# The output projection of the first block: the two panels of its first two pairs multiplied in alternation

**Profile.** One profiled execution on the slowest core, in us unless ns is written; L12 is line 12 of the kernel. 1 busy time (PEld: TensorE's weight loads), 2 busy tenths in 40 slices (PEclk: granted clock), 3 DMA queues, 4 the chain that ended last, 5 costly groups with the idle time before them and its releaser, 6 DMA issues.

```text
span 3439.6 us, 42270 instructions
## 1 busy us (share of the span) xinstructions
PE 3350.8 (97%) x15606; PEld 2748.9 (80%) x15606; DVE 1958.2 (57%) x2680; ACT 1336.1 (39%) x1896; POOL 216.9 (6%) x174
## 2 busy tenths in 40 slices
PE   7999999999999999999999999999999999999999
PEld 5878777888888888877778888888888777888887
DVE  4677766564446544578754544464446985454444
ACT  4455434432224332445644322342224565442223
POOL 1000000000000000026100000000000550000000
PEclk9999999999999999999999999999999999999999
DMA  4333332233333333322221333333333222123332
GB/s 130 99 86 86 98 92 89 87 113 98 98 98 90 94 98 98 92 86 78 82 80 56 97 98 98 89 107 95 96 89 94 86 86 74 62 85 95 93 95 86
DMA packets 426827, 314.26 MB, mean 91 GB/s; under 512 B 17512, under 2 KB 423456, under 8 KB 426672
## 3 DMA queue, kind: packets, MB, share of 16 engines
q1 hardware_dynamic: 422880, 302.13, 29.3%
q0 software_dynamic: 2896, 8.49, 0.8%
q10 hardware_dynamic: 896, 1.54, 0.1%
HBM read 309.99 MB, written 2.13 MB: 91 GB/s over the span
## 4 chain that ended last, share of the span: by engine, by line
PE 87%; DVE 8%; ACT 2%; issue 2%; DMA 0%; ACTq 0%; DVEq 0%
PE G L722 76%; PE G L888 2%; DVE w_lo L1978 1%; PE G L869 1%; DVE arena L1827 1%; ACT w_hi L1246 1%; DVE small L1826 1%; PE B L711 1%; PE G L661 1%; PE B L640 1%; PE B L612 1%; PE G L907 1%; PE G L922 1%; PE B L572 0%; PE B L989 0%
## 5 line engine op out<-in xcount | busy, mean ns | idle before, releaser
L1246 ACT ACTIVATE w_hi<-raw 128x1024 fp32r<-128x1024 f32 x579 | 613.6, 1060 | 1470.2 <-PE G L722 1411.8
L1978 DVE TENSOR_TENSOR w_lo<-raw,w_hi 128x1024 fp32r<-128x1024 f32 x580 | 718.8, 1239 | 673.7 <-ACT w_hi L1246 671.1
L722 PE MATMUL G<-y_hi,w_hi 128*128 128x512 f32 x2320 | 915.3, 395 | 9.1 <-DVE w_lo L1978 8.3
L722 PE MATMUL G<-y_hi,w_lo 128*128 128x512 f32 x2320 | 903.5, 389 | 0.0
L722 PE MATMUL G<-y_lo,w_hi 128*128 128x512 f32 x2320 | 903.0, 389 | 0.0
L722 PE MATMUL G<-xn_hi,w_hi 128*128 128x512 f32 x1808 | 710.6, 393 | 9.5 <-DVE w_lo L1978 5.0
L722 PE MATMUL G<-xn_hi,w_lo 128*128 128x512 f32 x1808 | 704.1, 389 | 0.0
L722 PE MATMUL G<-xn_lo,w_hi 128*128 128x512 f32 x1808 | 703.8, 389 | 0.0
L722 PEld LDWEIGHTS G<-y_hi,w_hi 128*128 128x128 f32 x2320 | 435.5, 188 | 111.4 <-issue 16.5
L722 PEld LDWEIGHTS G<-y_lo,w_hi 128*128 128x128 f32 x2320 | 435.6, 188 | 93.3 <-issue 4.6
L722 PEld LDWEIGHTS G<-y_hi,w_lo 128*128 128x128 f32 x2320 | 435.4, 188 | 91.2
(11 more groups left out here) (431 smaller groups left out, 3116.4 us busy)
## 6 DMA issues: line engine op xcount, KB each, us to landing
raw<-in_w_in SPq DMA_DIRECT2D x128, 512.0 KB, 4.4
raw<-in_ffn_w_gate SPq DMA_DIRECT2D x88, 512.0 KB, 4.0
raw<-in_ffn_w_up SPq DMA_DIRECT2D x88, 512.0 KB, 5.2
raw<-in_ffn_w_down SPq DMA_DIRECT2D x64, 512.0 KB, 4.3
raw<-in_w_mlp_up SPq DMA_DIRECT2D x32, 512.0 KB, 4.6
raw<-in_w_mlp_down SPq DMA_DIRECT2D x32, 512.0 KB, 4.3
raw<-in_xa_wkv SPq DMA_DIRECT2D x32, 512.0 KB, 4.5
raw<-in_w_out SPq DMA_DIRECT2D x24, 512.0 KB, 4.3
```

The costliest lines, as they stand in the source:

```text
L722: m = pe.matmul(bank[:, 0:n], a[:, k, kt, :], b[:, kt * S:kt * S + n], start=(kt == tiles[0] and t == 0), stop=(kt == tiles[-1] and t == 2))
L1246: act.activation(w_hi[:, k], raw[:, 1 - q, :, k * P:(k + 1) * P], ACT.Copy).then_inc(s_whi, 1)
L1978: dve.tensor_tensor(w_lo[:, k], raw[:, 1 - q, :, k * P:(k + 1) * P], w_hi[:, k].bitcast(F32), ALU.subtract)\
```

**Old kernel.**

| | us |
|---|---|
| median of 3 runs | 3443.09 |
| lowest and highest run | 3441.97 and 3445.67 |
| span of the profiled execution, first to last instruction | 3439.6 |
| TensorE busy in the span | 3350.8 (97%) |
| VectorE busy | 1958.2 (57%) |
| ScalarE busy | 1336.1 (39%) |
| GpSimd busy | 216.9 (6%) |

**Task.**

```python
merged = (gates[:, :, 0] * jnp.einsum('bse,ed->bsd', ya, w_branch_a[l])
          + gates[:, :, 1] * jnp.einsum('bse,ed->bsd', yb, w_branch_b[l])
          + gates[:, :, 2] * jnp.einsum('bse,ed->bsd', yc, w_branch_c[l]))
h = h + jnp.einsum('bsd,de->bse', merged, w_out[l])     # the product that is touched
hn = rms_norm(h, norm_mlp_g[l])
up = jax.nn.relu(jnp.einsum('bsd,df->bsf', hn, w_mlp_up[l]))
h = h + jnp.einsum('bsf,fd->bsd', up * up, w_mlp_down[l])
```

**Modification.** For the first two pairs of `wo`, `pair` is replaced by a new function `both_panels`, which takes the contraction's tile as the outer loop and both panels inside it. For pair 0 the order in a tile is hi*hi of panel 0, hi*hi of panel 1, hi*lo of 0, of 1, lo*hi of 0, of 1. For pair 1 it is the three matmuls of panel 0 and then the three of panel 1. Both wait at their start for `s_wlo` at 2n+2, that is for both places of the weights. Pairs 2 and 3 go through `pair` as before. The number of matmuls is the same, and the programs of the other four engines have the same instructions and waits in the same order.

```diff
+            def both_panels(n, q, moving, i, ready):
+
+                hi, lo = moving
+                pe.wait_ge(s_free, n - 1)
+                pe.wait_ge(s_wlo, 2 * n + 2)
+                for kt in range(KT):
+                    if i == 0:
+                        ready(0, kt)
+                    terms = [(k, t) for t in range(3) for k in range(2)] if i == 0 else [(k, t) for k in range(2) for t in range(3)]
+                    for k, t in terms:
+                        a, b = ((w_hi, hi), (w_hi, lo), (w_lo, hi))[t]
+                        m = pe.matmul(G[2 * q + k][:, :], a[:, k, kt, :], b[:, kt * S:(kt + 1) * S],
+                                      start=(kt == 0 and t == 0), stop=(kt == KT - 1 and t == 2))
+                        if kt == KT - 1 and t == 2:
+                            m.then_inc(s_mm, 1)
...
-            gemm("wo", y, ready=by_tile(split_v, ("merged",)))
+            ready = by_tile(split_v, ("merged",))
+            for i in range(NPAIR["wo"]):
+                n = P0["wo"] + i
+                if i < 2:
+                    both_panels(n, n % 2, y, i, ready)
+                else:
+                    pair("wo", i, n, n % 2, y, y, S)
```

**Estimate beforehand.** TensorE, busy 97% of the span, was taken to bound the kernel. Waits of 2.91 + 4.91 + 2.04 = 9.86 us plus 3.0 for the slower clock gave 12.9 on 3443.1: 3456.0 us, range 3452.0 to 3459.0.

**After the run.** The edit hardly moved the run time (+0.35%).

| | before | after |
|---|---|---|
| median, us (runs) | 3443.09 (5) | 3455.94 (5) |
| lowest and highest | 3441.49, 3445.67 | 3454.13, 3457.09 |
| span of the profiled execution | 3439.6 | 3452.3 |
| TensorE busy in the span | 3350.8 | 3354.8 |
| ratio to before | | 1.0035, 95% interval 1.0024 to 1.0046 |

A forecast was written before the change was run, and what follows sets the result against it.

The forecast's parts named there:

- Step 1: Start of pair 0 in `wo`: TensorE waits for place 1 of the weights, refilled after `cmix`'s last panel; 2.91 us.
- Step 2: From pair 0 to pair 1: both places are refilled one after the other behind pair 0's end; 4.91 us.
- Step 3: From pair 1 to pair 2: TensorE waits for the refill of place 0 only; 2.04 us.
- Step 4: After the waits: transfers and later waits shift along, no slack absorbs the delay, so 9.86 us counts in full.
- Step 5: Matmuls changing bank each time in pairs 0 and 1: cost 0, bounds 3.7 us gain to 7.7 us loss.
- Step 6: TensorE's clock halves behind the first two idle stretches, not the third: 1.5 us a fall, 3.0 us in all.
- rival of one fall or none: Clock halves behind at most one of `wo`'s new idle stretches: 3453.0 to 3454.5 us; chance 0.17.
- rival of three falls: Clock also halves behind the third idle stretch, 1.88 us long, ahead of pair 2: 3457.5 us; chance 0.22.

The follow-up runs named there:

- run with the weights ahead of the norm steps: Changed kernel, but behind pair 0 of `wo` ScalarE and VectorE prepare both places' weights before the norm steps and panel 1's evacuation; 3454.75 us, ratio 1.0036.
- run with a lead of five tiles: Changed kernel, but in both pairs panel 0 leads by 15 matmuls and place 1 is awaited only at panel 1's first matmul; 3444.03 us, ratio 1.0003.
- The repeats: The changed kernel, unaltered, traced twice more, one execution each; 3452.32 and 3456.70 us.
- run of the second pair alone: Changed kernel, but only pair 1 of `wo` alternates, by tile, and pair 0 runs one panel behind the other; 3447.05 us, ratio 1.0012.
- first pair alone: Changed kernel, but only pair 0 of `wo` alternates, by matmul, and pair 1 runs one panel behind the other; 3451.53 us, ratio 1.0029.

**Why the prediction was right.**

The forecast was 3456.0, the median 3455.94. Part of that closeness is luck, since the runs spread over 3 us and the ratio's interval goes from 8 to 16 us; the parts tell more.

*Step 1* worked out 2.91 us and the trace has 3.08 - 0.23 = 2.85. The subtraction starts 1.76 us after the last matmul as in the earlier trace rows, and TensorE follows 1.32 later in place of the 1.38 taken from the earlier trace rows.

*Step 2* worked out 4.91 from `xo`'s seam. From the last matmul of panel 0 at 708.63 the rounding, first subtraction, second rounding, evacuation and second subtraction start at +0.49, +1.58, +2.58, +3.38 and +3.98, where the prediction had +0.48, +1.57, +2.58, +3.38 and +3.98; TensorE goes on at +5.35, which makes 4.90. The run with the weights ahead of the norm steps confirmed what this chain is made of.

*Step 3* worked out 2.04; 728.59 - 725.64 - 0.91 = 2.04.

*Step 4* said that nothing gives the waits back. The distances behind the phase grew by 0.18 us over 2696, so it was right.

*Step 5* took 0 for the alternation, and the run with a lead of five tiles measured 0.00 on the whole phase. The bounds (3.7 us of gain, 7.7 of loss) were wide for want of a row; both were far off. The pace of 216 ns that the Trainium skill gives for an isolated matmul (TensorE: Matmul & The Clock Gate, section on the back-to-back issue gap) did not come with the alternation either: in the middle of that run's alternating stretch a row of two matmuls starts 0.45 us after the last, 0.2265 for each.

*Step 6* was right in kind and a little small in size. The waits make 9.79 of the phase's 13.28 us; the rest is the clock, 1.7 us a fall and not 1.5: pair 0 took 708.63 - 696.48 = 12.15 us for 46 steps where 10.42 is the full pace, pair 1 12.34 for 47 steps where it is 10.65. The low stretches are 3.4 us, a little longer than the 3.2 from which I worked it out. What step 6 could not see is that two falls were this trace's draw. The repeats had one fall, and two with one of them double. So the rival of one fall or none, with its chance of 0.17, is not another theory but another execution of the same kernel. The rival of three falls (0.22) had its cost borne out once, by the doubled fall, but not its mechanism: behind the 1.88 us of step 3 the clock was full in every trace. In the run of the second pair alone my expectation made the same mistake, with a fall that came in one trace of three.

**What to carry to other kernels.**

Where a producer refills the operand's only place as soon as its last reader is through, the order of the reader's work sets how much of the refill is covered: count the matmuls between the ends of two panels, not the matmuls. Interleaving two accumulations brings their ends together, and takes that cover away, even though not a single instruction is added; here panel ends 12 matmuls apart (13 steps, 2.94 us) covered the refill of 2.95, and ends 7, 3 or 1 apart did not. If two accumulations must be interleaved, let one lead by that distance, as the run with a lead of five tiles did (ends 16 apart).

**What the runs showed of the hardware that I had not expected.**

The granted clock after an idle stretch is not a function of its length. In the runs here a stretch of 2.56 us was followed by half clock in one trace of three, one of 2.69 in two of three traces of the changed kernel and in both other kernels that have it unfilled, one of 2.33 (first pair alone) not; 1.88 never in seven traces, while 1.99 elsewhere did. The 4.7 us fell in three of three. A low stretch cost 1.7 us as a rule and about twice that once. TensorE kept at work with matmuls of no use through waits of the same length stayed at full clock in the one trace taken, and the phase was 3.2 us shorter.
